# A decoder layer's unit loop: compact head norms, side work dealt over all units, page products in halves

## The chip, the cores and the metric

One core of a Trainium2 chip runs the whole program. The metric is the device time in microseconds; the median of three runs of the kernel before is 2857.15 us.

## The reference

One inference step of a hybrid decoder layer, on 512 prompt tokens and on 8 sample tokens, each with 2048 past tokens in a paged cache. The parts that matter here, shortened:

```
q, k, v, z, xbc, dt = split(rmsnorm(x) @ w_in)
# head group A: 8 heads, two softmax maps each
w = softmax(s[0] + alibi) - lam * softmax(s[1] + alibi)
o = w @ v
o = o * rsqrt(mean(o*o over the 128 columns of a head) + 1e-5) * w_subln * 0.8
# sample tokens: the same with keys and values gathered by page_table
# head group B: 16 heads of a state space mixer
xbc = silu(conv_b + sum(xbc shifted * conv_w))        # 12 tiles of 128 channels
dt = softplus(dt + dt_bias);  y = ssd_scan(xbc, dt)
y = rmsnorm_by_group((y + d_skip * x) * silu(z)) * w_ssm_norm
h = x + concat(o, y) @ w_out;  h = h + relu(rmsnorm(h) @ w_up)**2 @ w_down
```

After it come a gated embedding and a final norm.

## The kernel before

Activations lie transposed: features on the 128 partitions, the 512 + 8 tokens as columns. Every large projection is a stream of weight slabs (SyncE loads 512 KB, ScalarE makes the high part, VectorE the low part, TensorE multiplies three products; lines 1166 to 1192), and such streams fill most of the time before and after the part that is changed. Each engine's program is written out by hand, in order; between engines there are counting semaphores only. What an engine issues behind a wait is therefore late with it.

The part that is changed is the unit loop. A unit is one head and one block of 128 queries: u = 4 h + q, 32 units, and unit q of a head has q + 1 blocks of keys. Each engine has its own loop over steps s, and in step s:

- TensorE (lines 1360 to 1411): the scores of unit s for both maps (`scores`), the product of one group of four value pages of the sample tokens (`page_values(s + 4)`), the transposes of the weights of unit s - 2 (`turn`), in every fourth step the values of a head (`values`, s % 4 == 3) and the sum of squares over its columns (`head_sum`, s % 4 == 1).
- VectorE (lines 1932 to 1979): bias and maximum of unit s (`biased`), inverse sums of unit s - 1 (`inverse`), the difference of the two maps of unit s - 2 (`weights`), the placing of page weights (`place`), and side work: the taps of the convolution (`taps`, three operations), the products of SiLU (`silu`), pieces of the step-size computation (`dt_step`), and in steps with s % 4 == 3 the head norm (`head_norm`: a reciprocal of 128x512, then a multiply).
- ScalarE (lines 730 to 778): exponentials of unit s, the scale of the second map (s - 1), the copy of the transposed weights (s - 3), the first term of a tap, sigmoids in pairs, and for the head norm a copy, a square and the root (`head_root`, s % 4 == 2). Exp, Sigmoid and Sqrt each need another table.
- SyncE (lines 500 to 518): four value pages of 512 KB for each group, into three buffers in turn, each once `page_values` has freed it (semaphore `s_vu`); after group 27 the stored z rows are loaded back over one of the buffers, and the last four groups use the other two.

The head's sum, root and inverse are of all 512 tokens, the same on each of the 128 partitions: `ones` times the squares spreads the sum over them. PSUM bank 5 holds the head's values, then its sum; `values` of the next head waits for the root (`n_rt`). From step 32 on TensorE also turns the x rows of the scan (lines 1392 to 1408), which `x_rows` scales. Behind the loop come the scan's products; GpSimd's first large task there waits for x rows. The order of side work is one list of steps in each engine's loop, such as `if 4 <= s < CT + 4: taps(s - 4)` with CT = 12.

Of the kernel before, what the change touches and what calls it, by code (L numbers as in the profile page):

```python
# [23 lines left out]
P = 128  # L24
# [71 lines left out]
def build(nc, d, d_out):  # L96
    ctx = ExitStack()
    with ctx:
# [9 lines left out]
        def sb(name, shape, dt, where, delta=0):  # L108
            return nc.alloc_sbuf_tensor_at(name, [P] + shape, dt, offset=off[where] + delta)[:]
# [38 lines left out]
        rsum = const("rsum", [3, 2])  # L148
        halfs = const("halfs", [2])

        xt = sb("xt", [QB, D_MODEL], F32, "PJ")
# [88 lines left out]
        wnew = sb("wnew", [P], F32, "XX", 17664)  # L240
        oacc = sb("oacc", [AW], F32, "WL", 4096)
        yb = sb("yb", [4, SEQ], F32, "WL")
# [158 lines left out]
        def _(sp):  # L401
# [110 lines left out]
            sp.wait_ge(a_t, UN)  # L512
            sp.wait_ge(n_o, NH - 1)
            for t in range(2):
# [67 lines left out]
        def _(act):  # L582
# [142 lines left out]

            def head_root(h, q_=hq, bank=5, n=SEQ):
                act.wait_ge(n_s, h + 1)
                A(q_[:, 0:n], ps[:, bank, 0:n], ACT.Sqrt, bias=epsc[:, 1:2], scale=1.0 / P).then_inc(n_rt, 1)

            for s in range(UN + 7):  # L730
                if s < UN:
                    a_exp(s)
                if 1 <= s <= UN:
                    a_second(s - 1)
                if 3 <= s < UN + 3:
                    a_wcopy(s - 3)
                if s >= 8 and s % QB == 0:
                    h = s // QB - 2
                    a_out(h)
                    if h:  # L740
                        act.wait_ge(n_o, h)
                    A(hq if h < NH - 1 else hq7, ps[:, 5, :], ACT.Square).then_inc(n_q, 1)
                if 8 <= s < UN + 4 and s % QB == 2:
                    head_root(s // QB - 2)

                if s == 7:
                    act.wait_ge(d_v, 1)
                    A(sp5[1][0:NSH], sp5[1][0:NSH], ACT.Exp, scale=-1.0).then_inc(d_s, 1)
                    A(hcol[0:NSH, 2:3], hcol[0:NSH, 1:2], ACT.Exp).then_inc(d_s, 1)
                if s == 9:  # L750
                    act.wait_ge(d_v, 2)
                    A(sp5[3][0:NSH], sp5[2][0:NSH], ACT.Ln).then_inc(d_s, 1)
                if s == 31:
                    act.wait_ge(e_t, 3)
                    act.wait_ge(s_dor, 2)
                    A(decb, ps[:, 7, 256:320].rearrange("p (h c) -> p h c", c=QB), ACT.Exp).then_inc(e_dx, 1)
                if s == 32:
                    act.wait_ge(e_c, 4)
                    A(dsk, dsk, ACT.Exp).then_inc(e_dx, 1)
                if s == 37:  # L760
                    for g in range(2):
                        act.wait_ge(e_t, g + 4)
                        A(btok[:, :, g, :], ps[:, 6 + g, :].rearrange("p (c n) -> p c n", c=QB), ACT.Copy)\
                            .then_inc(e_bc, 1)
                if s == 15:
                    act.wait_ge(d_v, 3)
                    A(ecat[0:NSH, 0:NB], sp5[4][0:NSH, SEQ:T], ACT.Exp).then_inc(d_s, 1)
                if 3 <= s < CT + 3:
                    a_tap(s - 3)
                if s % 2 == 0 and 6 <= s < CT + 6:  # L770
                    a_sigmoid(s - 6)
                    a_sigmoid(s - 5)
                if s % 2 == 0 and 24 <= s < 32:
                    a_sigmoid(CT + s - 24)
                    a_sigmoid(CT + s - 23)
                if s == 4:
                    act.wait_ge(c_dv, 1)
                    A(csr, pj[:, TX:TX + CT, SEQ:T], ACT.Sigmoid).then_inc(c_de, 1)
# [51 lines left out]
            act.wait_ge(f_y, NSH)  # L830
            act.wait_ge(n_o, NH + 1)
            for t in range(NH):
# [301 lines left out]
        def _(pe):  # L1134
# [135 lines left out]

            def page_values(n):

                pe.wait_ge(s_wz, n + 2)
                pe.wait_ge(s_vp[V_SET[n]], 64 * (V_TURN[n] + 1))
                w0 = 8 - 8 * (n // PAGES)
                for f in range(2):
                    for j in range(4):
                        last = mm(ps[32 * j:32 * j + 32, 6 + f, :], zpad[:, n % 2, j, w0:w0 + 32],  # L1278
                                  vpage[V_SET[n]][:, j, f * 512:(f + 1) * 512],
                                  start=False, stop=(n == 4 * NB - 1))  # L1280
                last.then_inc(s_vu, 1)

# [61 lines left out]
            def values(h):  # L1344
                pe.wait_ge(a_wt, 4 * (h + 1))
                if h >= 1:
                    pe.wait_ge(n_rt, h)
                for k in range(QB):
# [5 lines left out]

            def head_sum(h, q_=hq, bank=5, n=SEQ):

                pe.wait_ge(n_q, h + 1)
                mm(ps[:, bank, 0:n], ones, q_[:, 0:n], start=True, stop=True).then_inc(n_s, 1)

            for s in range(UN + 5):  # L1360
                if s < UN:
                    scores(s)
                if s < UN - 4:
                    page_values(s + 4)
                if 2 <= s < UN + 2:
                    turn(s - 2)
                if 7 <= s < UN + 5 and s % QB == 3:
                    values(s // QB - 1)
# [40 lines left out]
                if s >= 9 and s % QB == 1:  # L1409
                    pe.wait_ge(a_oc, s // QB - 1)  # L1410
                    head_sum(s // QB - 2)

# [231 lines left out]
        def _(dve):  # L1644
# [287 lines left out]
            for s in range(UN + 7):  # L1932
# [4 lines left out]
                if 2 <= s < UN + 2:  # L1937
                    weights(s - 2)
                if s + 5 < 4 * NB:
                    place(s + 5)  # L1940
# [9 lines left out]
                if s == 5:  # L1950
                    dve.wait_ge(c_de, 1)
                    link(tt(xnew, xnew, csr, ALU.mult))
                if 4 <= s < CT + 4:
                    taps(s - 4)
                if s % 2 and 7 <= s < CT + 7:
                    silu(s - 7)
                    silu(s - 6)
                if s % 2 and 25 <= s < 33:
                    silu(CT + s - 25)
                    silu(CT + s - 24)  # L1960
                if s in (6, 8, 10, 12, 13, 15):
                    dt_step((6, 8, 10, 12, 13, 15).index(s))
                if s == 28:
# [8 lines left out]
                if s == 31:  # L1972
                    columns()
                if 33 <= s < 37:
                    for t in (2 * (s - 33), 2 * (s - 33) + 1):
                        x_rows(t)
                if 8 <= s < UN + 4 and s % QB == 3:
                    h = s // QB - 2
                    head_norm(h, pj[:, TQ + h, 0:SEQ], hq)
            for g in range(2):  # L1980
# [23 lines left out]
            for s in range(10):  # L2004
                if s in (1, 2):
                    if s == 2:
                        dve.wait_ge(n_o, NH + 1)
                    lo(SL_OUT + s - 1)
# [240 lines left out]
```

## Time and profile before

| what | value |
|---|---|
| median of 3 runs | 2857.15 us (2853.06 to 2857.38) |
| the profiled execution's own time | 2856.58 us |
| its span, first to last instruction | 2854.8 us |
| TensorE busy | 2687.3 us, 94% |
| VectorE busy | 1332.4 us, 47% |
| ScalarE busy | 777.8 us, 27% |
| mean granted clock of TensorE | 0.971 |
| bytes moved by the transfers | 396.42 MB |

The unit loop runs from 603.5 us (the first scores) to some 824 us of the span. Shares over the whole span say little of it, since TensorE's projections are outside; the views below are cut by time.

### The profile page before, as it was taken

How to read it: one execution, taken by the hardware profiler on the slowest of the kernel's cores; microseconds unless marked ns; L12 is line 12 of the kernel's file. 1: busy time of each engine (PE TensorE's matmuls, PEld its weight loads, DVE VectorE, ACT ScalarE, POOL GpSimd, SP SyncE). 2: the span in 40 equal slices, each digit the busy share in tenths (PEclk: the TensorE clock that was granted, in tenths of full speed). 3: DMA queues.
4: the chain of work that ended last, by engine and by line, in shares of the span. 5: the costliest groups of instructions: out<-in, count | busy, mean ns of one | idle time of the engine just before them, and what ended most of it. 6: DMA issues, size and time to landing. Idle time of an engine off the chain costs nothing.

```text
span 2854.8 us, 50050 instructions
## 1 busy us (share of the span) xinstructions
PE 2687.3 (94%) x21661; PEld 2563.3 (90%) x21661; DVE 1332.4 (47%) x1501; ACT 777.8 (27%) x967; POOL 585.9 (21%) x290
## 2 busy tenths in 40 slices
PE   7999999966767999999999999999999999999998
PEld 7999999922245999999999999999999999999998
DVE  4277777629668323433333333343343333336433
ACT  3111111137643213222222222222222222223222
POOL 0098999200036010100000000001000000002322
PEclk9999999989867999999999999999999999999999
DMA  4388898398713222333333333323333233322233
GB/s 131 111 282 269 281 300 287 121 372 347 287 52 109 92 81 77 102 97 97 104 97 97 96 97 104 97 91 110 97 103 98 90 103 97 102 91 88 90 96 113
DMA packets 294895, 396.42 MB, mean 139 GB/s; under 512 B 14773, under 2 KB 256051, under 8 KB 292982
## 3 DMA queue, kind: packets, MB, share of 16 engines
q1 hardware_dynamic: 271688, 380.23, 40.8%
q10 hardware_dynamic: 22990, 13.01, 1.5%
q8 instruction: 170, 2.79, 0.4%
q14 instruction: 47, 0.39, 0.0%
HBM read 377.71 MB, written 15.58 MB: 138 GB/s over the span
## 4 chain that ended last, share of the span: by engine, by line
PE 80%; DVE 7%; POOL 5%; DMA 4%; issue 2%; ACT 1%; SPq 1%; ACTq 0%; DVEq 0%; POOLq 0%
PE ps L1178 25%; PE ps L1180 25%; PE ps L1183 25%; POOL kpage L1027 3%; DMA kpage<-in_cache_k 1%; DMA vpage<-in_cache_v 1%; DVE wl L1653 1%; PE ps L1278 1%; POOL dl L1072 1%; DVE hq L1868 1%; PE ps L1541 1%; DVE yb L1847 1%; DVE se L1810 1%; POOL bx L1080 1%; DMA xs<-in_x_sample 0%
## 5 line engine op out<-in xcount | busy, mean ns | idle before, releaser
L1178 PE MATMUL ps<-uh,wh 128*128 128x260 f32 x4512 | 1184.8, 284 | 19.3 <-DVE wl L1653 13.8
L1180 PE MATMUL ps<-ul,wh 128*128 128x260 f32 x4512 | 1180.7, 283 | 0.0
L1653 DVE TENSOR_TENSOR wl<-raw,wh 128x1024 fp32r<-128x1024 f32 (+1 forms) x418 | 579.8, 1387 | 1248.0 <-ACT wh L607 1247.9
L607 ACT ACTIVATE wh<-raw 128x1024 fp32r<-128x1024 f32 (+1 forms) x418 | 440.7, 1055 | 1803.8 <-PE ps L1183 1758.2
L1183 PE MATMUL ps<-uh,wl 128*128 128x260 f32 x4512 | 907.9, 283 | 0.0
L1178 PEld LDWEIGHTS ps<-uh,wh 128*128 128x128 f32 x4512 | 853.4, 189 | 21.8 <-DVE wl L1653 10.1
L1180 PEld LDWEIGHTS ps<-ul,wh 128*128 128x128 f32 x4512 | 851.5, 189 | 0.0
L1183 PEld LDWEIGHTS ps<-uh,wl 128*128 128x128 f32 x4512 | 696.6, 189 | 0.0
L1178 PE MATMUL ps<-hh,wh 128*128 128x260 f32 x2048 | 536.6, 283 | 0.0
L1180 PE MATMUL ps<-hl,wh 128*128 128x260 f32 x2048 | 534.5, 282 | 0.0
L1183 PE MATMUL ps<-hh,wl 128*128 128x260 f32 x2048 | 410.6, 282 | 0.0
L1027 POOL TENSOR_TENSOR kpage<-kpage,qbc 128x1024 f32<-128x1024 f32 x128 | 356.4, 2817 | 157.8 <-DMA kpage<-in_cache_k 157.5
L1178 PEld LDWEIGHTS ps<-hh,wh 128*128 128x128 f32 x2048 | 385.7, 188 | 2.5 <-DVE pj L2134 2.5
L1180 PEld LDWEIGHTS ps<-hl,wh 128*128 128x128 f32 x2048 | 385.3, 188 | 0.0
L1183 PEld LDWEIGHTS ps<-hh,wl 128*128 128x128 f32 x2048 | 314.6, 188 | 0.0
L1101 POOL TENSOR_TENSOR stm<-stm,ecol 128x1024 f32<-128x1024 f32 x8 | 16.2, 2029 | 1272.1 <-DMA stm<-in_state_ssm 1092.4
L1720 DVE TENSOR_REDUCE sc<-kpage 128x16 f32<-128x1024 f32 x128 | 154.5, 1213 | 75.4 <-POOL kpage L1027 75.4
L2134 DVE TENSOR_TENSOR pj<-pj,ps 128x1040 f32<-128x1040 f32 x128 | 157.5, 1230 | 0.0
L1087 POOL TENSOR_TENSOR acc<-acc,sq 128x520 f32<-128x520 f32 x20 | 27.0, 1351 | 443.9 <-ACT sq L856 190.4
L1278 PE MATMUL ps<-vpage,zpad 128*32 128x512 f32 x512 | 71.1, 677 | 39.5 <-DMA vpage<-in_cache_v 37.0
L1278 PEld LDWEIGHTS ps<-vpage,zpad 128*32 128x32 f32 x512 | 15.7, 117 | 77.1 <-issue 68.5
L1340 PEld LDWEIGHTS ps<-ident,se 128*128 128x128 f32 x80 | 10.7, 168 | 68.7 <-DVE se L1824 61.2
(333 smaller groups left out, 1532.1 us busy)
## 6 DMA issues: line engine op xcount, KB each, us to landing
kpage<-in_cache_k SPq DMA_DIRECT2D x128, 512.0 KB, 4.8
vpage<-in_cache_v SPq DMA_DIRECT2D x128, 512.0 KB, 5.9
raw<-in_w_up SPq DMA_DIRECT2D x128, 512.0 KB, 3.7
raw<-in_w_down SPq DMA_DIRECT2D x128, 512.0 KB, 3.4
raw<-in_w_in SPq DMA_DIRECT2D x88, 512.0 KB, 4.6
raw<-in_w_out SPq DMA_DIRECT2D x32, 512.0 KB, 3.5
raw<-in_w_ple_gate SPq DMA_DIRECT2D x32, 512.0 KB, 3.4
xt<-in_x_prompt SPq DMA_DIRECT2D x8, 1024.0 KB, 9.1
```

The source lines that it names most:

```text
L607: A(wh[:, c % 2, 0:elems], raw[:, c % 2, 0:elems], ACT.Copy).then_inc(hi_ready, 1)
L1027: pool.tensor_tensor(kpage[:, s], kpage[:, s], qbc[:, b], ALU.mult).then_inc(s_km, 1)
L1072: pool.tensor_tensor(dl[h % 4], dl[h % 4], cbt[:, g], ALU.mult).then_inc(f_m, 1)
L1080: pool.tensor_tensor(bx, stt[:, t % 2], bcc[:, t // 4], ALU.mult).then_inc(g_c, 1)
L1178: mm(ps[:, bank + 2 * m + f, 0:HALF], h_, xh[:, f * HALF:(f + 1) * HALF], start=st, stop=False)
L1180: mm(ps[:, bank + 2 * m + f, 0:HALF], h_, xl[:, f * HALF:(f + 1) * HALF], start=False, stop=False)
L1183: z = mm(ps[:, bank + 2 * m + f, 0:HALF], l_, xh[:, f * HALF:(f + 1) * HALF], start=False, stop=en)
L1278: last = mm(ps[32 * j:32 * j + 32, 6 + f, :], zpad[:, n % 2, j, w0:w0 + 32], vpage[V_SET[n]][:, j, f * 512:(f + 1) * 512], start=False, st ...
L1541: mm(ps[:, b + f, a0 - f * HALF:a1 - f * HALF], x_, ident[:, a0 - lo_c:a1 - lo_c], start=False, stop=False)
L1653: tt(wl[:, c % 2, 0:elems], raw[:, c % 2, 0:elems], wh[:, c % 2, 0:elems].bitcast(F32), ALU.subtract).then_inc(lo_ready, 1)
L1720: dve.tensor_reduce(sc[:, pg // PAGES, pg % PAGES, :], kpage[:, pg % 4].rearrange("p (c n) -> p c n", n=DK), AX, ALU.add)\
L2134: tt(x_, x_, group_view(g + j), ALU.add).then_inc(group_free, 1)
```

## The change

Four things are done.

1. The head norms of heads 0 to 6 go by tokens instead of by spread rows. TensorE sums the squares into four columns (tokens on partitions; `token_sums_of_head`, four products with one column), ScalarE takes the root of 128x4 and VectorE its reciprocal (`hrc`, in steps with s % 4 == 2), TensorE spreads the four columns over the partitions by a product with the identity (`inverse_spread`, s % 4 == 3), and VectorE multiplies from PSUM. `n_o` now counts two for each of these heads and `n_s` too. `values` of the next head waits for the multiply. Head 7 and the sample tokens keep the old way.
2. Side work is dealt out: a tap every second step from 4 to 26 (before: every step from 4 to 15), two SiLU products every fourth step from 9 on (before: every second step from 7), the step-size pieces in steps 5, 9, 13, 17, 21, 25 (before: 6, 8, 10, 12, 13, 15). The z sigmoids go in fours in steps 30 and 32 of ScalarE, their products in fours in steps 31 and 32 of VectorE (before: in pairs in steps 24 to 30 and 25 to 31).
3. Each page product is cut in two halves of 512 value columns, one ahead of `turn` and one behind it.
4. A buffer (`oacc`) moves to other space, since the taps' buffer is used for longer.

```
+            def token_sums_of_head(h):
+                pe.wait_ge(n_q, h + 1)
+                for q in range(QB):
+                    last = mm(ps[:, 5, q:q + 1], hq[:, q * P:(q + 1) * P], ones[:, 0:1], start=True, stop=True)
+                last.then_inc(n_s, 1)
+            def inverse_spread(h):
+                pe.wait_ge(n_o, 2 * h + 1)
+                for q in range(QB):
+                    last = mm(ps[:, 5, q * P:(q + 1) * P], hrc[:, q:q + 1].to_broadcast([P, P]), ident,
+                              start=True, stop=True)
+                last.then_inc(n_s, 1)
             def values(h):
                 pe.wait_ge(a_wt, 4 * (h + 1))
                 if h >= 1:
-                    pe.wait_ge(n_rt, h)
+                    pe.wait_ge(n_o, 2 * h)
...
             for s in range(UN + 5):          # TensorE
                 if s < UN:
                     scores(s)
+                if 11 <= s < UN + 4 and s % QB == 3:
+                    inverse_spread(s // QB - 2)
                 if s < UN - 4:
-                    page_values(s + 4)
+                    page_values(s + 4, (0,))
                 if 2 <= s < UN + 2:
                     turn(s - 2)
+                if s < UN - 4:
+                    page_values(s + 4, (1,))
...
                 if s >= 9 and s % QB == 1:
                     pe.wait_ge(a_oc, s // QB - 1)
-                    head_sum(s // QB - 2)
+                    token_sums_of_head(s // QB - 2)
...
                 if 8 <= s < UN + 4 and s % QB == 2:          # ScalarE
-                    head_root(s // QB - 2)
+                    act.wait_ge(n_s, 2 * (s // QB) - 3)
+                    A(hrc, ps[:, 5, 0:QB], ACT.Sqrt, bias=epsc[:, 1:2], scale=1.0 / P).then_inc(n_rt, 1)
-                if 3 <= s < CT + 3:
-                    a_tap(s - 3)
-                if s % 2 == 0 and 6 <= s < CT + 6:
-                    a_sigmoid(s - 6)
-                    a_sigmoid(s - 5)
-                if s % 2 == 0 and 24 <= s < 32:
-                    a_sigmoid(CT + s - 24)
-                    a_sigmoid(CT + s - 23)
+                if s % 2 and 3 <= s < 2 * CT + 3:
+                    a_tap(s // 2 - 1)
+                if s % QB == 0 and 8 <= s < 2 * CT + 8:
+                    a_sigmoid(s // 2 - 4)
+                    a_sigmoid(s // 2 - 3)
+                if s in (30, 32):
+                    for j in range(4):
+                        a_sigmoid(CT + 2 * (s - 30) + j)
...
+                if 8 <= s < UN + 4 and s % QB == 3:          # VectorE
+                    h = s // QB - 2
+                    o_ = pj[:, TQ + h, 0:SEQ]
+                    dve.wait_ge(n_s, 2 * h + 2)
+                    stt_(o_, o_, gcol[:, G_SUB:G_SUB + 1], ps[:, 5, :], ALU.mult, ALU.mult).then_inc(n_o, 1)
                 if s + 5 < 4 * NB:
                     place(s + 5)
-                if 4 <= s < CT + 4:
-                    taps(s - 4)
-                if s % 2 and 7 <= s < CT + 7:
-                    silu(s - 7)
-                    silu(s - 6)
-                if s % 2 and 25 <= s < 33:
-                    silu(CT + s - 25)
-                    silu(CT + s - 24)
-                if s in (6, 8, 10, 12, 13, 15):
-                    dt_step((6, 8, 10, 12, 13, 15).index(s))
+                if s % 2 == 0 and 4 <= s < 2 * CT + 4:
+                    taps(s // 2 - 2)
+                if s % QB == 1 and 9 <= s < 2 * CT + 9:
+                    silu((s - 9) // 2)
+                    silu((s - 7) // 2)
+                if s in (31, 32):
+                    for j in range(4):
+                        silu(CT + 4 * (s - 31) + j)
+                if s in (5, 9, 13, 17, 21, 25):
+                    dt_step(s // 4 - 1)
-                if 8 <= s < UN + 4 and s % QB == 3:
-                    h = s // QB - 2
-                    head_norm(h, pj[:, TQ + h, 0:SEQ], hq)
+                if 8 <= s < UN + 4 and s % QB == 2:
+                    dve.wait_ge(n_rt, s // QB - 1)
+                    dve.reciprocal(hrc, hrc).then_inc(n_o, 1)
...
-            sp.wait_ge(n_o, NH - 1)          # SyncE, ahead of the state loads
+            sp.wait_ge(n_o, 2 * NH - 2)
```

## Rows read from the trace of the kernel before

**Rows 1.** the page's forty slices, busy tenths: VectorE, transfers

```profile
DVE  4277777629668323433333333343343333336433
...
DMA  4388898398713222333333333323333233322233
```

**Rows 2.** busy time by stretch: PE, PEld, DVE, ACT, POOL, clock, transfer share, GB/s

```profile
590.00:680.00 90.00, 58.36 (x333) 20.81 (x329) 51.97 (x152) 50.20 (x103) 0.00 (x0) 0.81 1.02 414
680.00:740.00 60.00, 40.21 (x245) 14.44 (x237) 50.26 (x131) 40.86 (x87) 0.00 (x0) 0.89 0.78 283
740.00:775.00 35.00, 23.55 (x134) 8.27 (x137) 17.35 (x59) 22.69 (x45) 0.00 (x0) 0.90 0.93 362
775.00:812.00 37.00, 24.91 (x120) 14.96 (x112) 22.47 (x54) 22.05 (x45) 0.00 (x0) 0.63 0.00 1
```

**Rows 3.** what SP's queue waited for, 560 to 830 us

```profile
SPq L473 <- PE ps L1278: 38.6, 10, 7.8
```

**Rows 4.** timeline, page products of units 11 and 27: start, us

```profile
668.08 1.92 PE L1278 MATMUL ps<-vpage,zpad 128*32 128x512 f32 x16 [0.81 <-DMA vpage<-in_cache_v]
...
774.52 1.92 PE L1278 MATMUL ps<-vpage,zpad 128*32 128x512 f32 x16 [1.84 <-DMA vpage<-in_cache_v]
```

**Rows 5.** timeline, starts of scores (L1331) and what VectorE did

```profile
678.65 0.80 PE L1331 MATMUL ps<-pj 64*128 64x128 f32 x4
...
685.64 3.38 DVE L1892 RECIPROCAL sp<-sp 16x520 f32<-16x520 f32 x1
...
722.55 0.92 PE L1331 MATMUL ps<-pj 64*128 64x384 f32 x4
...
731.82 0.49 PE L1331 MATMUL ps<-pj 64*128 64x128 f32 x4
...
733.95 0.29 DVE L1810 CUSTOM_DVE_ANT_0 se<-ps,alibi 128x128 f32<-128x128 f32 x1
...
740.33 0.92 PE L1331 MATMUL ps<-pj 64*128 64x384 f32 x4
...
778.90 0.49 PE L1331 MATMUL ps<-pj 64*128 64x128 f32 x4
```

**Rows 6.** VectorE lines: ns min/median/max, first and last start

```profile
L1868 DVE RECIPROCAL hq<-hq x9: 539/3344/3347, 677.1 to 853.1; 128x512 f32<-128x512 f32 x8, 128x64 f32<-128x64 f32 x1
...
L1871 DVE SCALAR_TENSOR_TENSOR pj<-pj,gcol,hq x9: 752/752/971, 680.5 to 853.7; 128x512 f32<-128x512 f32 x8, 128x64 f32<-128x64 f32 x1
...
L1860 DVE TENSOR_TENSOR pj<-yb,eb x12: 683/686/689, 652.6 to 720.8; 128x512 f32<-128x512 f32 x12
...
L1847 DVE SCALAR_TENSOR_TENSOR yb<-pj,cwcol,yb x36: 743/749/752, 631.6 to 705.0; 128x511 f32<-128x511 f32 x12, 128x510 f32<-128x510 f32 x12, 128x509 f32<-128x509 f32 x12
```

**Rows 7.** TensorE: values, head sum, 128x128 products; one-column products

```profile
776.65 2.32 PE L1349 MATMUL ps<-wt,vtok 128*128 128x512 f32 x8
...
764.77 1.02 PE L1358 MATMUL ps<-hq,ones 128*128 128x512 f32 x2
...
824.96 1.95 PE L1415 MATMUL ps<-pj 128*128 128x128 f32 x16
...
L1626 PE MATMUL ps<-ones,acc x8: 344/352/352, 2837.2 to 2838.6; 128*128 128x1 f32 x8
```

**Rows 8.** ScalarE's table loads ahead of z sigmoids (L724)

```profile
L724 ACT ACT_TABLE_LOAD  x4: 1283/1283/1283, 757.4 to 800.2; - x4
```

**Rows 9.** timeline around steps 28 and 31 to 35

```profile
782.51 0.90 PE L1340 MATMUL ps<-ident,se 128*128 128x128 f32 x3 [3.11 <-DVE se L1824]
...
811.15 0.16 DVE L1818 RECIPROCAL rsum<-sums 128x2 f32<-128x2 f32 x1
...
811.59 0.72 ACT L682 ACTIVATE se<-se,rsum 128x512 f32<-128x512 f32 x1 [5.13 <-DVE rsum L1819]
...
813.43 0.27 ACT L759 ACTIVATE dsk<-dsk 128x64 f32<-128x64 f32 x1
...
823.12 1.28 DVE L1913 TENSOR_TENSOR xd<-ps,dtk 128x512 f32<-128x512 f32 x2
```

More of the change, by code:

```diff
@@ L149, in build @@
         halfs = const("halfs", [2])
+        hrc = const("hrc", [QB])
         xt = sb("xt", [QB, D_MODEL], F32, "PJ")
@@ L240, in build @@
         wnew = sb("wnew", [P], F32, "XX", 17664)
-        oacc = sb("oacc", [AW], F32, "WL", 4096)
+        oacc = sb("oacc", [AW], F32, "WH", 4096)
         yb = sb("yb", [4, SEQ], F32, "WL")
@@ L724, in a_sigmoid, with head_root @@
                     A(eb[:, j % 4], pj[:, TZ + j - CT, :], ACT.Sigmoid).then_inc(c_e, 1)
-            def head_root(h, q_=hq, bank=5, n=SEQ):
-                act.wait_ge(n_s, h + 1)
+            def head_root(h, q_, bank, n=SEQ):
+                act.wait_ge(n_s, h + NH)
                 A(q_[:, 0:n], ps[:, bank, 0:n], ACT.Sqrt, bias=epsc[:, 1:2], scale=1.0 / P).then_inc(n_rt, 1)
@@ L740, in _ @@
                     if h:
-                        act.wait_ge(n_o, h)
+                        act.wait_ge(n_o, 2 * h)
                     A(hq if h < NH - 1 else hq7, ps[:, 5, :], ACT.Square).then_inc(n_q, 1)
                 if 8 <= s < UN + 4 and s % QB == 2:
-                    head_root(s // QB - 2)
+                    act.wait_ge(n_s, 2 * (s // QB) - 3)
+                    A(hrc, ps[:, 5, 0:QB], ACT.Sqrt, bias=epsc[:, 1:2], scale=1.0 / P).then_inc(n_rt, 1)
                 if s == 7:
@@ L749, in _ @@
                     A(hcol[0:NSH, 2:3], hcol[0:NSH, 1:2], ACT.Exp).then_inc(d_s, 1)
-                if s == 9:
+                if s == 11:
                     act.wait_ge(d_v, 2)
@@ L764, in _ @@
                             .then_inc(e_bc, 1)
-                if s == 15:
+                if s == 22:
                     act.wait_ge(d_v, 3)
                     A(ecat[0:NSH, 0:NB], sp5[4][0:NSH, SEQ:T], ACT.Exp).then_inc(d_s, 1)
-                if 3 <= s < CT + 3:
-                    a_tap(s - 3)
-                if s % 2 == 0 and 6 <= s < CT + 6:
-                    a_sigmoid(s - 6)
-                    a_sigmoid(s - 5)
-                if s % 2 == 0 and 24 <= s < 32:
-                    a_sigmoid(CT + s - 24)
-                    a_sigmoid(CT + s - 23)
+                if s % 2 and 3 <= s < 2 * CT + 3:
[6 more added lines that the diff above has]
+                        a_sigmoid(CT + 2 * (s - 30) + j)
                 if s == 4:
@@ L830, in _ @@
             act.wait_ge(f_y, NSH)
-            act.wait_ge(n_o, NH + 1)
+            act.wait_ge(n_o, 2 * NH)
             for t in range(NH):
@@ L1269, in _, with page_values @@
                 last.then_inc(s_rt3, 1)
-            def page_values(n):
+            def page_values(n, fs=(0, 1)):
                 pe.wait_ge(s_wz, n + 2)
@@ L1275, in page_values @@
                 w0 = 8 - 8 * (n // PAGES)
-                for f in range(2):
+                for f in fs:
                     for j in range(4):
@@ L1280, in page_values @@
                                   start=False, stop=(n == 4 * NB - 1))
-                last.then_inc(s_vu, 1)
+                if fs[-1] == 1:
+                    last.then_inc(s_vu, 1)
             pe.wait_ge(s_vso, 1)
@@ L1353, in _, with head_sum @@
             pe.wait_ge(s_vso, 3)
-            def head_sum(h, q_=hq, bank=5, n=SEQ):
+            def head_sum(h, q_, bank, n=SEQ):
                 pe.wait_ge(n_q, h + 1)
                 mm(ps[:, bank, 0:n], ones, q_[:, 0:n], start=True, stop=True).then_inc(n_s, 1)
+            def token_sums_of_head(h):
[9 more added lines that the diff above has]
+                last.then_inc(n_s, 1)
             for s in range(UN + 5):
@@ L1973, in _ @@
                     columns()
+                if s == 33:
+                    dve.wait_ge(c_m, JOBS)
                 if 33 <= s < 37:
@@ L2006, in _ @@
                     if s == 2:
-                        dve.wait_ge(n_o, NH + 1)
+                        dve.wait_ge(n_o, 2 * NH)
                     lo(SL_OUT + s - 1)
```

## The prediction

> **What bounds the kernel now.** I read the page's forty slices first [rows 1]. The edits all lie in slices 9 to 12, the unit loop, the only stretch where VectorE reaches nine tenths and the transfers eight at the same time. What counts there is which engine is full when, so next came the busy time by stretches [rows 2]. From 590 to 680 us the transfers run at 414 GB/s with a share above 1: the value pages arrive as fast as they can, and no engine's work is on the path. From 680 to 740 VectorE is busy 50.3 of 60 us and the transfers fall to 283 GB/s. From 740 to 775 they are back at 362. From 775 no page is left, and TensorE works at a granted clock of 0.63. So the loop has three parts with three limits, and the reader is to see that VectorE's time is worth something in the second and third alone. The waits of SP's queue say the same from the other side: 38.6 us in which page loads waited for a page product to free a buffer [rows 3].
>
> The page products of units 11 and 27 start at 668.1 and 774.5 us [rows 4]: sixteen more page groups in 106.4 us, 6.7 each. How fast could the transfers bring them? Between 680 and 775 they moved 60 x 283 + 35 x 362 = 29.7 MB [rows 2]; at 414 GB/s that takes 71.6 us instead of 95. So the last group can't land before about 752, and 22 to 23 us is all that this part can give back, whatever VectorE saves.
>
> **Part 1, compact head norms.** Per head 0 to 6 the reciprocal of 128x512 (3.34 us, [rows 6]) goes; one of 128x4 stands in for it, about 0.16 us as the other small ones, and the multiply of 0.75 us stays [rows 6], now reading PSUM. Seven times 3.2 us is 22 us of VectorE, of which five fall before unit 28. Added on TensorE: four products with one column each, in place of the sum, whose two instructions take 1.02 us. The nearest row has such products (two instructions each) at 0.29 to 0.35 us, eight of them within 1.8 us, at 1.2 GHz [rows 7], hence 0.9 to 1.8; I take 1.0, no change. Then four 128x128 products with the identity: eight such, as sixteen instructions, took 1.95 us [rows 7], so 1.0 us. They run after the scores of the fourth unit, while TensorE would wait for VectorE's softmax, so I cost them at nothing; without that cover 7 us over the loop. On ScalarE the root shrinks by 0.4 us, its table loads stay. The next head's values now wait for the multiply, which VectorE does right after the weights; turn and half a page product cover its 0.75 us.
>
> **Part 2, side work dealt out.** Twelve taps of 3 x 0.75 us, the SiLU products of 0.69 [rows 6] and the step-size work stood in units 4 to 17. Now a tap comes every second unit to 26, two products and one step-size piece at every fourth. Units 4 to 11 gain nothing by it (the transfers bound them), but what moves out of them must fit behind 16 to 26. It does if a tap with the placing, 2.4 us, fits between the weights of one unit and the scores of the next: transposes 0.4 (three took 0.90 us at the low clock, [rows 9]), half a page product 0.96 [rows 4], scores and their way to VectorE 1.0 [rows 5], together 2.4. That is even, with nothing over. The long step-size pieces (unit 17 gets a reciprocal of 3.38 us, [rows 5]) stick out by some 4 us in all. ScalarE's sigmoids each cost a table load there and back, 1.28 us each [rows 8]; their number to unit 28 is nearly the same, and ScalarE's 40.9 us between 680 and 740 [rows 2] are 4.5 for each of the nine units there, under 5; I add 2 us for the uneven ones.
>
> **Part 3, halves.** Before, all of the page product (1.92 us) ran between scores and transposes, under the softmax on VectorE. The second half now stands between the transposes and the next scores, and TensorE's order is fixed. In a light unit that is 0.96 us on the cycle; bounds 0 (transposes come earlier than before and it is hidden by taps) and 0.96 in each of sixteen units, 15.4 us. Four units with hardly a side task took 740.33 - 722.55 = 17.8 us [rows 5], one of them late by the reciprocal: the scores of 731.82 were read at 733.95, usually 0.67 after, so 1.5 late. After: 17.8 - 1.5 + 3.8 = 20.1 us for four units, 5.03 each. By bytes one group needs 2.1 MB / 414 GB/s = 5.07 us. The two limits stand on top of each other, which is why I take the upper bound.
>
> **The sum.** Unit 11's product starts at 668.1 as before (it waits for its transfer). Then two halves, transposes and the values of the head (2.32, [rows 7]), 0.96 + 0.3 + 0.96 + 2.3 + 0.2, so unit 12's scores start at 672.8 instead of 678.65 [rows 5]. Sixteen units of 5.03 us, 80.5, and 4 + 2 us make 759.3; the transfers allow 752 + 4.5 = 756.5. I take 760 where 778.90 was [rows 5]: **-19 us**, bounds -22.4 and 0 (all taps stick out, 8 x 2.3).
>
> Units 28 on: unit 28's bias no longer waits for the reciprocal, -1.3. In unit 31 the reciprocal (-3.3) goes and two more z products come (+1.3): -2. Then the z sigmoids. Four are in ScalarE's unit 32, behind the scale, two copies, the head's square and a small exponential, which took it from 811.59 to 813.70 [rows 9], and behind a table load: 0.4 + 2.1 + 1.3 + 4 x 0.6 = 6.3 us after VectorE's small inverse. VectorE waits for them inside unit 32, and behind that wait are the weights of unit 31, their transposes, the values of head 7 and all x rows. By rows: from the small inverse at 811.15 to the last x rows at 824.4, 13.25 us [rows 9], with a reciprocal of 3.3 us in it. After, weights at +7.5, two x rows to +9, x turns to +11, root, inverse, spread and multiply to +13.8, values to +16.3, the last turns and x rows to +18.7: **+5.4**. Bounds: 0, if ScalarE runs ahead, and +7. Sum of this part +2 us.
>
> Nothing else is touched on the path. POOL's first task waits for x rows, SP's state loads for the count of head norms that is now 14, at the same place; both move with the loop. So -19 + 2 = -17 against the profiled execution's 2856.6 us, which is 0.6 below the median of the runs: **2840 us**.
>
> A rule to weigh: in unit 32 the rows give a loss, since ScalarE stands idle there for 5.1 us in any case [rows 9] and its table loads are off the path. The Trainium skill, ScalarE: Activation LUTs, section Table sets: the hidden batching unit, says to gather activations by table set, as each change of set costs a load. By it, making four pairs of z sigmoids two groups is a gain; the trace has each load at 1.28 us, and by the rule alone the sum would be rival (c)'s.
>
> **The rivals.** (a) The cycle is longer than the transfers: TensorE waits for VectorE, VectorE for ScalarE, and the 2.4 against 2.4 us doesn't close. With 5.6 us per unit, sixteen units cost 9 us more: 2849. For it speaks that the slack is nil; against it that the buffers of three groups even out single late units. Chance 0.17. (b) The clock. From 775 to 812 TensorE was busy 24.9 us at 0.63 [rows 2], three quarters of the time at 1.2 GHz; up to 782.5 it had stood idle for 3.1 us behind a reciprocal [rows 9]. If the smoother units keep 2.4 GHz, some 7 us of this go: 2833. Against it: without pages TensorE has little work there in any case. Chance 0.13. (c) Batching wins: four pairs of z sigmoids became two groups, two pairs of loads of 1.28 us fall away [rows 8], 5.1 us, and VectorE finds the sigmoids done: 2840 - 5.4 - 5.1, 2830. Against it speaks ScalarE's idle time, 5.1 us just there [rows 9]. Chance 0.07. (d) Slower, by one mechanism: the order of TensorE chains everything. If neither taps nor halves overlap, units 12 to 27 go from 100.3 us to 100.3 - 5 x 3.2 + 4 x 2.3 (four more taps) + 15.4 = 109, 8.6 more, and with the end 2867. It decides once these units take over 100.3 / 16 = 6.3 us each, where I forecast 5.0. Against it: taps are VectorE's and halves TensorE's, and they run side by side by construction. Chance 0.08. What is left, 0.55, is the forecast, with 2834 to 2846 around it. That the change takes no time off because the transfers bound the loop anyway isn't possible by more than the cap above: they stood idle for 23 us.
>
> **How the numbers follow.** 0.2% is 5.7 us, about what a measurement of this kernel can tell from no change. Faster by more: 0.54 of the forecast, (b), (c) and 0.13 of (a), 0.87. Within it: 0.04 of (a) and 0.01 each of the forecast and (d), 0.06. Slower: the rest of (d), 0.07. The range: low end the cap of 22.4 with no loss at the end and part of the clock's gain, 2828; high end 10 us from the units and 6 lost at the end, 2853.
>
> **What would show it.** Right: the transfers' share near 1 from 680 to about 750; the last page product near 755; 3.3 us reciprocals only for head 7; score starts 5.0 us apart; VectorE waiting 4 us or more for a sigmoid on the pj tile in unit 32; from unit 28 on nearly as long as before. Wrong: transfer share still under 0.9 after 680 with VectorE idle (then TensorE's chain is the limit, (a) or (d)), a granted clock near 1 after 775 (b), or no wait for the z sigmoids (c).

## The result: a third of the forecast gain

The changed kernel takes 2851.68 us (median of 20 runs, 2843.67 to 2855.27) where the kernel before takes 2857.08 (20 runs); the ratio is 0.9977, interval 0.9971 to 0.9983. That is 5.4 us faster, where 17 were forecast. The profiled execution of the changed kernel took 2847.1 us with a span of 2845.3, so between the two profiled executions the difference is 9.5 us. The stretches below explain that difference. The profiled execution was the fourth fastest of twenty; the other 4.1 us, between 9.5 and 5.4, stand in no profile, and their cause is open.

The changed kernel's forty slices, the lines that answer to [rows 1]:

```profile
DVE  4277777627668224333334333333333333346433
...
DMA  4388898499623222332333233323333333322233
```

The transfers' busy tenths, 9 and 9 in slices 9 and 10 and 6 in slice 11 where it was 9, 8 and 7: they end sooner. By stretch (columns as in [rows 2]):

```profile
590.00:680.00 90.00, 59.88 (x367) 19.16 (x358) 43.16 (x155) 45.46 (x103) 0.00 (x0) 0.87 1.03 415
680.00:740.00 60.00, 48.40 (x301) 19.36 (x302) 45.88 (x132) 45.79 (x96) 0.00 (x0) 0.94 0.97 367
740.00:775.00 35.00, 24.72 (x143) 11.40 (x141) 22.79 (x73) 22.75 (x48) 0.00 (x0) 0.88 0.58 211
775.00:812.00 37.00, 26.08 (x137) 20.79 (x137) 16.27 (x43) 20.74 (x41) 4.10 (x4) 0.61 0.00 0
```

From 680 to 740 us the transfers' share went from 0.78 to 0.97 and their rate from 283 to 367 GB/s, while VectorE fell from 50.3 to 45.9 us busy. From 775 to 812 the clock is 0.61, where it was 0.63 in [rows 2]. SP's queue waits for page products for less time, 27.9 us against 38.6 [rows 3]:

```profile
SPq L474 <- PE ps L1280: 27.9, 16, 5.5
```

The loop has to be cut in two to read the result. Unit 12's scores start at 673.52 us (678.65 in [rows 5]), unit 28's at 767.02 (778.90), and the last x rows end at 815.8 us (824.4 in [rows 9]). So 11.9 us had been won at unit 28, and 8.6 were left at the end of the loop: units 28 on take 48.8 us where they took 45.5.

**The cycle of four units.** The changed kernel's timeline of units 12 to 15, TensorE and those who release it (start, duration; L1334 scores, L1343 transposes, L1280 half a page product, L1367 token sums, L1374 the spread, L1352 values; L746 the root on ScalarE; on VectorE L2008 the small reciprocal, L1832 bias and maximum, L1846 the weights):

```profile
673.52 0.49 PE L1334 MATMUL ps<-pj 64*128 64x128 f32 x4
...
675.79 0.55 PE L1343 MATMUL ps<-ident,se 128*128 128x128 f32 x3 [0.79 <-DVE se L1846]
...
676.27 1.06 PE L1280 MATMUL ps<-vpage,zpad 128*32 128x512 f32 x8
...
677.26 0.70 PE L1334 MATMUL ps<-pj 64*128 64x256 f32 x4
...
680.11 0.66 PE L1343 MATMUL ps<-ident,se 128*128 128x128 f32 x4 [1.15 <-DVE se L1846]
...
680.70 1.07 PE L1280 MATMUL ps<-vpage,zpad 128*32 128x512 f32 x8
...
681.70 1.05 PE L1367 MATMUL ps<-ones,hq 128*128 128x1 f32 x8
...
682.68 0.92 PE L1334 MATMUL ps<-pj 64*128 64x384 f32 x4
...
686.89 1.13 PE L1334 MATMUL ps<-pj 64*128 64x512 f32 x4
...
687.25 1.28 ACT L746 ACT_TABLE_LOAD   x1
...
688.54 0.26 ACT L746 ACTIVATE hrc<-ps,epsc 128x4 f32<-128x4 f32 x1
...
688.84 0.18 DVE L2008 RECIPROCAL hrc<-hrc 128x4 f32<-128x4 f32 x1 [0.94 <-ACT hrc L746]
688.96 0.69 DVE L1832 CUSTOM_DVE_ANT_0 se<-ps,alibi 128x512 f32<-128x512 f32 x1
...
689.07 1.16 PE L1374 MATMUL ps<-ident,hrc 128*128 128x128 f32 x8 [1.05 <-DVE hrc L2008]
...
690.16 1.07 PE L1280 MATMUL ps<-vpage,zpad 128*32 128x512 f32 x8
...
690.70 0.47 DVE L1846 SCALAR_TENSOR_TENSOR se<-se,rsum 128x256 f32<-128x256 f32 x1
...
691.23 0.44 PE L1343 MATMUL ps<-ident,se 128*128 128x128 f32 x2
...
691.60 1.06 PE L1280 MATMUL ps<-vpage,zpad 128*32 128x512 f32 x8
...
692.60 2.42 PE L1352 MATMUL ps<-wt,vtok 128*128 128x512 f32 x8
...
694.95 0.49 PE L1334 MATMUL ps<-pj 64*128 64x128 f32 x4
```

Two things are to be seen. Behind each set of transposes stands half a page product of 1.06 us, and the next scores only behind that. And in unit 15 the scores are done at 688.0, but the spread starts at 689.07: it waits for VectorE's small reciprocal, that waits for ScalarE's root, and the root stands behind a table load which itself stands behind the copies of the step. The same wait holds VectorE: its reciprocal is written ahead of unit 15's bias, so the bias starts only at 688.96, behind 0.94 us of idle time, and the weights for the next transposes are out at 691.17. Spread and half product end at 691.23, so the two ways to the transposes are equally long, and both begin with the wait for the root.

The four units take 3.74, 5.42, 4.21 and 8.06 us, 21.43 together. Units 8 to 11 and units 20 to 23 take 21.41 each; units 16 to 19 take 25.3, with the long step-size reciprocal among them, and units 24 to 27 take 25.4, with waits for pages. From 672 to 742 us no page product waits for its pages, which speaks against the transfers as what makes the period; g2 below tests it. The forecast was 20.1 us for four such units, with the transfers' 20.3 on top.

The waits of the loop name the same (total, times, longest):

```profile
DVE hrc L2008 <- ACT hrc L746: 9.1, 7, 3.3
...
DVE pj L1885 <- ACT eb L725: 3.6, 1, 3.6
```

**The end.** Timeline of steps 32 and 33, ScalarE's z sigmoids (L725), VectorE's z products (L1885), the weights of unit 31 (L1846) and their transposes:

```profile
797.65 1.28 ACT L725 ACT_TABLE_LOAD   x1
798.95 2.21 ACT L725 ACTIVATE eb<-pj 128x520 f32<-128x520 f32 x4
799.61 2.53 DVE L1885 TENSOR_TENSOR pj<-pj,eb 128x520 f32<-128x520 f32 x4 [3.60 <-ACT eb L725]
...
802.06 0.75 DVE L1846 SCALAR_TENSOR_TENSOR se<-se,rsum 128x512 f32<-128x512 f32 x1
...
802.87 1.12 PE L1343 MATMUL ps<-ident,se 128*128 128x128 f32 x4 [5.26 <-DVE se L1846]
```

VectorE stands idle for 3.60 us until the first z sigmoid is out, then makes four products, and only behind them come the weights of unit 31, 6.7 us after those of unit 30 at 795.40.

### The profile page after: what moved, and what is told of

Read it like the earlier page. It is cut to its first block, busy times and chain, and to the rows that moved or that the text cites. A ratio compares the mean times of both kernels' runs of the same rounds, so it can differ in the third digit from the quotient of the medians.

```text
span 2845.3 us, 50273 instructions
## 1 busy us (share of the span) xinstructions
PE 2697.8 (95%) x21759; PEld 2573.8 (90%) x21759; DVE 1307.7 (46%) x1501; ACT 772.4 (27%) x965; POOL 586.1 (21%) x290
## 4 chain that ended last, share of the span: by engine, by line
PE 84%; DVE 5%; POOL 3%; DMA 3%; issue 2%; SPq 1%; ACT 1%; ACTq 0%; DVEq 0%; POOLq 0%
PE ps L1180 26%; PE ps L1182 26%; PE ps L1185 26%; POOL kpage L1029 2%; PE ps L1280 1%; DMA vpage<-in_cache_v 1%; DMA kpage<-in_cache_k 1%; DVE wl L1675 1%; PE ps L1563 1%; POOL dl L1074 1%; DVE se L1832 1%; PE ps L1352 0%; PE ps L1334 0%; DMA xs<-in_x_sample 0%; SPq L470 0%
## 5 line engine op out<-in xcount | busy, mean ns | idle before, releaser
L1280 PE MATMUL ps<-vpage,zpad 128*32 128x512 f32 x512 | 75.0, 670 | 30.3 <-DMA vpage<-in_cache_v 30.2
L1343 PEld LDWEIGHTS ps<-ident,se 128*128 128x128 f32 x80 | 9.8, 156 | 57.2 <-DVE se L1846 54.1
L1832 DVE CUSTOM_DVE_ANT_0 se<-ps,alibi 128x128 f32<-128x128 f32 (+3 forms) x64 | 28.9, 489 | 70.5 <-PE ps L1334 70.2
```

The lines of the kernel that those rows point to most:

```text
L1832: dve.tensor_tensor_reduce(se[:, u % 3, c, 0:n], ps[:, (2 * u + c) % 3, 0:n], alibi[:, x0:x0 + n], 1.0, LOW, ALU.add, ALU.max, nmx[:, u % ...
```

## The experiments

Twelve kernels ran, each on a chip beside the kernel before, g3 in a single run and the others in several. Differences of whole times are of medians; the kernel before, run beside them, had medians of 2857.6 us (e1 to e4), 2857.8 (f1 to f4) and 2858.5 (g1 to g4), and where a difference is to the kernel before it is to the one of these that ran beside. Two durations are read from each profile: from unit 12's first scores to unit 28's, and from there to the end of the last x rows. They leave out what comes before unit 12: the loop's first scores start anywhere from 601.8 to 607.5 us in these profiles.

| kernel | median us | ratio to before, interval | units 12 to 27 | unit 28 on |
|---|---|---|---|---|
| before | 2857.1 | 1 | 100.3 | 45.5 |
| changed | 2851.7 | 0.9977 (0.9971 to 0.9983) | 93.5 | 48.8 |
| e1 whole page product | 2848.0 | 0.9968 (0.9956 to 0.998) | 95.2 | 46.1 |
| e2 z sigmoids earlier | 2842.3 | 0.9946 (0.9933 to 0.996) | 94.0 | 41.1 |
| e3 root first | 2847.1 | 0.9963 (0.995 to 0.9977) | 91.7 | 48.9 |
| e4 old norm | 2853.1 | 0.9982 (0.9973 to 0.9991) | 93.5 | 50.5 |
| f1 root first, z earlier | 2837.7 | 0.9926 (0.9913 to 0.994) | 93.1 | 39.4 |
| f2 the same, whole product | 2838.9 | 0.9925 (0.9911 to 0.9938) | 89.3 | 39.4 |
| f3 halves alone | 2864.8 | 1.0027 (1.0018 to 1.0036) | 106.9 | 43.3 |
| f4 dealt out alone | 2848.1 | 0.9965 (0.9952 to 0.9979) | 89.3 | 52.2 |
| g1 compact norm alone | 2847.3 | 0.9962 (0.9948 to 0.9975) | 95.4 | 38.6 |
| g2 changed, light pages | 2840.2 | 0.9932 (0.9917 to 0.9948) | 89.9 | 48.8 |
| g3 f2 with light pages | 2829.7, one run | | 88.0 | 39.5 |
| g4 dealt out, z earlier, old norm | 2842.8 | 0.9949 (0.9936 to 0.9963) | 89.7 | 47.0 |

The theory to test: TensorE's written order sets the units from 12 on, through the half behind the transposes and the spread behind the root; behind unit 28 it is the z sigmoids. Its rivals: the transfers still hold the loop, or the halves pay for themselves.

**e1, whole page product.**

```
-                    page_values(s + 4, (0,))
+                    page_values(s + 4)
...
-                if s < UN - 4:
-                    page_values(s + 4, (1,))
```

> The changed kernel with the page product whole again ahead of the transposes. Chain theory (TensorE's order sets the units; a half behind the transposes costs 0.9 us in three of four units, 0.2 in the fourth): a group of four units falls from 21.4 us to the 20.3 that the transfers need; the loop is 4 to 6 us shorter than with halves, some 2846 us. Rival (the halves let the transposes start earlier and pay for themselves): equal to the changed kernel or up to 4 us slower. Rival (transfers bound the loop): no difference.

2848.0 us, 3.7 below the changed kernel; the two intervals overlap, so for this kernel alone a small gain is likely and not shown. Unit 12 took 2.75 us instead of 3.74, as expected. But the fourth unit took 11.1 us instead of 8.06, and the group 23.8 where 20.3 was expected. Its stretch and rows of its units 14 and 15, transposes, scores, spread and whole page product:

```profile
680.00:740.00 60.00, 45.65 (x289) 20.45 (x285) 45.75 (x136) 45.60 (x93) 0.00 (x0) 0.89 0.93 355
```

```profile
687.78 0.33 PE L1343 MATMUL ps<-ident,se 128*128 128x128 f32 x1 [1.87 <-DVE se L1844]
688.04 1.13 PE L1334 MATMUL ps<-pj 64*128 64x512 f32 x4
...
691.21 2.08 PE L1374 MATMUL ps<-ident,hrc 128*128 128x128 f32 x8 [2.04 <-DVE hrc L2006]
...
693.21 3.48 PE L1280 MATMUL ps<-vpage,zpad 128*32 128x512 f32 x16
```

The same spread took 1.16 us in the changed kernel and the same product 1.92 at 2.4 GHz. TensorE had stood idle for 1.87 us up to 687.8, waiting for the weights of unit 12, and after 1.4 us of work for 2.04 up to 691.2, waiting for the root's reciprocal, and ran at 1.2 GHz behind that; from 680 to 740 the granted clock is 0.89 against 0.94. The Trainium skill, TensorE: Matmul & The Clock Gate, section HAM oscillation — how this bites in real kernels, describes a loop in which a wait for a transfer behind each group of products brings the clock down. This trace agrees in that a wait between products comes before the lower clock, with the durations above; here the waits are for VectorE and ScalarE, not for transfers.

**e2, z sigmoids earlier.**

```
-                if s in (30, 32):
+                if s in (29, 30):
                     for j in range(4):
-                        a_sigmoid(CT + 2 * (s - 30) + j)
+                        a_sigmoid(CT + 4 * (s - 29) + j)
...
-                if s in (31, 32):
+                if s in (30, 31):
                     for j in range(4):
-                        silu(CT + 4 * (s - 31) + j)
+                        silu(CT + 4 * (s - 30) + j)
```

> The changed kernel with the two groups of z sigmoids in steps 29 and 30 of ScalarE and their products in 30 and 31 of VectorE, so none in step 32. Stall theory: VectorE's wait of 3.6 us in step 32 goes and its 2.5 us of products move ahead; weights of unit 31 come 4 to 6 us earlier, the whole 3 to 5 us shorter than the changed kernel. Rival (the end of the loop is bound elsewhere, by the half clock of TensorE or by GpSimd): less than 1 us.

2842.3 us, 9.4 below the changed kernel, with intervals apart. Units 12 to 27 are unchanged (94.0 us); unit 28 on takes 41.1 us instead of 48.8. So by the profiles the place of the z sigmoids costs 7.7 us, and by the medians more than the 3 to 5 expected: the wait is 3.6 and the products 2.5; what makes the rest was not taken apart.

**e3, root first.**

```
             for s in range(UN + 7):          # ScalarE
+                if 8 <= s < UN + 4 and s % QB == 2:
+                    act.wait_ge(n_s, 2 * (s // QB) - 3)
+                    A(hrc, ps[:, 5, 0:QB], ACT.Sqrt, ...).then_inc(n_rt, 1)
                 if s < UN:
                     a_exp(s)
```

> The changed kernel with ScalarE's root of a head ahead of the exponentials of the same step instead of behind the copies. Chain theory: VectorE's wait for the root (0.94 us a head, 9.1 in all) goes, the spread product follows the scores at once, the fourth unit falls from 8.1 to 7.1 us: 4 to 7 us shorter than the changed kernel over seven heads. Rival (exponentials delayed by the table loads hold the softmax): no gain, or up to 4 us slower.

The same three lines go from their old place behind the copies.

2847.1 us, 4.5 below the changed kernel. In its profile unit 15 takes 7.3 us (689.91 to 697.18) instead of 8.06 and the whole group 20.6:

```profile
691.07 1.16 PE L1374 MATMUL ps<-ident,hrc 128*128 128x128 f32 x8
...
691.18 0.69 DVE L1832 CUSTOM_DVE_ANT_0 se<-ps,alibi 128x512 f32<-128x512 f32 x1 [0.17 <-PE ps L1334]
...
693.47 0.44 PE L1343 MATMUL ps<-ident,se 128*128 128x128 f32 x2 [0.25 <-DVE se L1846]
```

The spread now stands right behind the scores, and TensorE still waits 0.25 us for the weights behind it: with the root in time the spread costs nothing. The two intervals still overlap, so the medians alone show the gain as likely; the shorter group stands in the profile.

**e4, old norm.** The kernel before with parts 2, 3 and 4 of the change.

> The kernel before with side work dealt out and halves, but the old head norm with its reciprocal of 128x512. Chain theory: VectorE idles 3.2 us in each fourth unit while TensorE makes the values, so the reciprocal is nearly hidden up to unit 28 and the compact norm with its wait for the root buys nothing there: the loop to unit 28 within 3 us of the changed kernel; behind it the reciprocals of steps 31 and 35 cost 3 to 6 us. Total 0 to 6 us above the changed kernel. Rival (22 us of VectorE saved are what made the gain): 10 us or more above the changed kernel, at or above the kernel before.

2853.1 us, 1.4 above the changed kernel, with overlapping intervals. Units 12 to 27 take 93.5 us with the old norm and 93.5 with the new one. So in the changed kernel the compact norm buys nothing ahead of unit 28: the reciprocal of 3.34 us lies where VectorE waits for the values and the next scores anyway (3.15 us idle ahead of unit 16). Up to unit 23 the old norm is even 2.7 us shorter (65.4 us against 68.2), since it has no wait for the root; units 24 to 27, where pages are waited for, take that back.

**f1 and f2, the two edits together, with halves and without.**

> The changed kernel with both of the edits that paid: the root ahead of the exponentials, and the z sigmoids in steps 29 and 30. Halves kept. The two lie in different stretches (units 11 to 27, and 28 on), so additive: 9.4 + 4.6 us below the changed kernel, 2838 us; groups of four units of 20.3 to 20.7 us, which is the transfers' limit. Rival (run-to-run starts of the loop hide the root's part): 2842, no better than the z edit alone.

> The same two edits with the page product whole ahead of the transposes. Clock theory (with the product whole TensorE idles in one piece of 2 us before and behind the root, its clock falls to 1.2 GHz in the fourth unit, and that eats what the other three save; the root first removes the gap): clock above 0.93 from 590 to 740 us, 2 to 5 us below the same kernel with halves. Rival (transfers already bound that one): within 1 us of it. Rival (halves are needed to keep the clock whatever the root does): clock at 0.89 or less from 680 to 740 us and 0 to 4 us slower.

f1 takes 2837.7 us and f2 2838.9. f1 is 14.0 below the changed kernel, as the sum of e2 and e3 says, and 20.1 below the kernel before; it is the fastest of those that compute everything, together with f2. Between the two the medians show no difference. Their profiles do: f2's units 12 to 27 take 89.3 us, with the transfers' share at 1.03 and the granted clock at 1.00 from 680 to 740 us, f1's 93.1. But f2's five runs fall into two groups: two, the profiled one among them, took 2831.7 and 2831.8 us at a mean granted clock of 0.973, and three took 2838.9 to 2840.3 at 0.971. f1's lie between 2836.9 and 2840.5. So one profile shows whole products keeping the clock once the idle time ahead of the root is gone; whether they keep it in the three slower runs is open, and with it whether halves are worth something as a guard of the clock.

**f3, halves alone** and **f4, dealt out alone**, each on the kernel before.

> The kernel before with the halves alone. Chain theory: units 12 to 17 are VectorE's (taps, reciprocals, step sizes) and take a half in their idle time on TensorE; the light units 18 to 27 lose 0.9 us each where no transfer is waited for, some 5 us; the whole 0 to 6 us slower than the kernel before. Rival (earlier transposes help, or less idle time keeps the clock): 1 to 5 us faster.

> The kernel before with the side work dealt out alone: old norm, whole page product. With the run that had halves and the old norm this shows the halves without the norm. If the halves keep the clock: 680 to 740 us at a lower clock than the 0.94 of the changed kernel, and slower than 2853 us, the run with halves. If the halves only cost: 3 to 5 us below that run.

f3 takes 2864.8 us: the halves alone make the kernel before 7.0 us slower, a little more than expected. f4, which has the moved buffer too, takes 2848.1 us: dealing out alone gives 9.7 us and is 5.0 below the same with halves (e4). Here are the stretch from 680 to 740 us of f4 and, from 672 to 742 us, the waits of its page products for their pages:

```profile
680.00:740.00 60.00, 41.76 (x263) 15.61 (x265) 58.28 (x142) 49.70 (x105) 0.00 (x0) 0.98 1.03 414
...
PE ps L1278 <- DMA vpage<-in_cache_v: 11.2, 8, 4.7
```

A transfer share of 1.03 at 414 GB/s with VectorE 58.3 of 60 us busy: this is the loop that the forecast had described, held by the transfers, and at a clock of 0.98 with whole products. Its last page product starts at 756.80 us. But its unit 28 on takes 52.2 us, the longest of all, with old reciprocals and late z sigmoids in one. The profile is of the fastest of f4's five runs, and here too the clock goes with the time: two runs at 2843.7 and 2844.6 us with a mean clock of 0.973 and 0.972, three at 2848.1 to 2853.0 with 0.966 to 0.968.

**g1, compact norm alone.**

> The kernel before with the compact head norms alone: side work crowded as before, whole page product. Theory: the reciprocals of 3.3 us stand on VectorE's chain there (three of them in units 12 to 17 and in the light units 19 and 23 partly), so here the norm does pay: 5 to 12 us faster than the kernel before. It pays only as long as VectorE is the limit, so the parts are not additive. Rival (the norm is worth its 1.4 us whatever else is done, the root's wait being as long as the reciprocal): within 3 us of the kernel before.

2847.3 us, 11.2 below the kernel run beside it, at the upper end of what was expected: the norm alone gives more than the whole change. By the profiles it gains 4.9 us in units 12 to 27 and 6.9 behind unit 28, where the reciprocals of steps 31 and 35 go and the z sigmoids stand in their old pairs.

**g2 and g3, light pages.** From group 5 on half the columns of each value page are loaded.

```
+                    hs = NH if u < 5 else NH // 2
-                    sp.dma_start(vpage[V_SET[u]][:, j, :], ...[bass.ds(idx, 1)]
+                    sp.dma_start(vpage[V_SET[u]][:, j, 0:hs * P], ...[bass.ds(idx, 1)][:, :, 0:hs]
```

> The changed kernel with half the columns of each value page loaded from group 5 on (the other half of the sample tokens' values is then wrong; all instructions stay). Chain theory: units 12 to 28 stay at 90 to 93 us from the first to the last scores, since TensorE's order sets them; only units 4 to 11 shorten, from 5.6 us each to 5.35. Rival (transfers still hold the loop after the change): units 12 to 28 fall to 80 us or less.

> The kernel with root first, z sigmoids early and whole page products, with the same light pages. Its groups of four units were at 20.2 us with the transfers' share at 1.03. If transfers bound it: units 12 to 28 fall from 89.3 to 76 to 82 us. If a chain bounds it: they stay above 86.

g2's stretch and the starts of its units 12 and 16:

```profile
680.00:740.00 60.00, 48.51 (x299) 19.80 (x299) 44.04 (x127) 44.07 (x94) 0.00 (x0) 0.94 0.68 212
```

```profile
671.65 0.49 PE L1335 MATMUL ps<-pj 64*128 64x128 f32 x4
...
693.08 0.49 PE L1335 MATMUL ps<-pj 64*128 64x128 f32 x4
```

The transfers move 212 GB/s instead of 367, and the group of units 12 to 15 takes 21.43 us, to the hundredth what it takes with whole pages. Units 12 to 27 fall only from 93.5 to 89.9 us, nearly all of it in the last four units (25.4 to 21.8 us), where the changed kernel waits for its last pages. Units 4 to 11, ahead of them, fell from 45.1 to 41.4 us, more than expected. So the transfers don't hold the changed kernel's units 12 to 23; its own chain does. g3 keeps 88.0 us, above the 86 that were named for a chain; but its clock fell (0.89 from 680 to 740), so that one run shows no clean limit.

**g4, dealt out and z earlier, old norm.**

> The kernel before with side work dealt out and the z sigmoids in steps 29 and 30; old norm, whole products. If the norm is worth nothing once the work is dealt: 2838 to 2841 us, like the best kernel of the study. If the reciprocals of steps 31 and 35 stand behind the earlier weights: 3 to 6 us more, 2843 to 2846.

2842.8 us, at the low end of the second case: 5.1 above f1 and 3.9 above f2, which is this kernel with the compact norm and the root first. Units 12 to 27 take 89.7 us (f2 89.3), unit 28 on 47.0 against 39.4. With the side work dealt out and without halves, all that the compact norm is worth lies behind unit 28.

## Why the prediction was wrong

**What bounds the kernel** was right: three stretches with three limits. f4 reaches the transfers' limit in the second, and its last page product at 756.8 us stands close to the 752 that was worked out for the last landing.

**Part 1, the norm.** "22 us of VectorE" was right and was worth little in the sum, since the sum took the cycle from TensorE. That the spread products cost nothing under the softmax holds too, once the root is in time (e3). What failed is that they, and VectorE's next bias with them, wait for a root that ScalarE makes late. That wait had no term in the sum. It is 0.94 us on VectorE and 1.05 on TensorE in unit 15, and putting the root first takes 0.8 us off the group of four; e3's median is 4.5 us lower.

**Part 2, dealing out.** Right for the taps: those of step 12 end at 678.05, and unit 13's bias starts at 678.10, 0.84 us behind its scores, where 0.66 is usual. Step 17's long reciprocal makes unit 18's bias 2.8 us late, TensorE runs at 1.2 GHz behind the gap, and units 16 to 19 are 3.9 us longer than their neighbours, where 4 in all were taken.

**Part 3 and the cycle.** The step that failed is the cycle of TensorE's order, put at 5.03 us a unit, just below the transfers' 5.07, so that the halves came out as free. It is 5.36 us, 21.43 for four units where 20.1 was worked out. 0.8 of these 1.3 us are the wait for the root, the term put at nothing. Of the other 0.5, the halves are a part: they were taken at 0.96 us each and last 1.06, with their successor 1.0 behind their start; what the rest is no run shows. Three pairs of kernels give the price of the halves: +7.0 us on the kernel before (f3), +5.0 on the dealt out one (e4 against f4), +3.7 on the full change (against e1). Only the first is a difference well outside the intervals; the other two point the same way, and f1 beside f2 shows none. No median shows them to pay.

**The sum to unit 28** was -19 us, and the profiled executions show -11.9. Of the 7.1 us missing, 5.3 are the cycle (16 units of 0.33 us more). About 1.9 are in units 24 to 27, which are 3.9 us longer than the cycle, where 2 were taken for uneven units: the chain before them has put the pages off, and the page products wait for them. **Behind unit 28** the forecast was +2 us and the profiles show +3.3, with the right mechanism, which was undersized: the stall that was put at 5.4 us is 7.7 by e2, and g1 shows 6.9 gained by the norm alone. That makes -8.6 at the end of the loop and -9.5 over the profiled executions; the median's 4.1 us on top of that are the part of the miss that stays open.

**One of the named signs misled.** A share of the transfers near 1 from 680 us on was to show the forecast right. It is 0.97 in the changed kernel, and yet the transfers don't hold it: they move 367 GB/s in that stretch, not 414, and g2 has the same period at a share of 0.68. The sign that told was the other one, score starts 5.0 us apart. Where the transfers do hold the loop, in f4, the page products are seen waiting for their pages.

**The rivals.** (a), a cycle above the transfers', in which TensorE waits for VectorE and VectorE for ScalarE, is what happened, with 2849 us worked out for it at 5.6 us a unit where 5.36 was measured; it had a chance of 0.17. (b) didn't: the clock from 775 us is 0.61. (c) didn't: the group of four sigmoids is waited for. The Trainium skill, ScalarE: Activation LUTs, section Table sets: the hidden batching unit, asks to gather activations by set. This case's runs differ from what the rule alone would give: four pairs spread over steps 24 to 30 (g1, 38.6 us from unit 28 on) come out shorter than two groups of four in steps 30 and 32 (changed, 48.8) and than groups in steps 29 and 30 (e2, 41.1). VectorE's wait for a sigmoid is 0.5 us in g1 and 3.6 in the changed kernel. Only the changed kernel and e2 differ in nothing else, so how much the pairs by themselves are worth isn't shown. (d) didn't: units 12 to 27 take 93.5 us, where it had 109. f3, with the halves alone, takes 106.9 there.

**The parts aren't additive.** Norm alone -11.2, dealing alone -9.7, both without halves (e1) -9.6, both with halves -5.4. The likely reading is that each of the first two takes VectorE's work off units 12 to 17 until the next limit, and there is one gap of 22 us for both. And dealing out moves the z sigmoids to where they cost what the norm wins: f4's units from 28 on take 6.7 us more than those of the kernel before, g1's 6.9 less.

## What to carry to other kernels

Where engines run fixed orders side by side, compute the period of each engine's order with its waits, not its busy time, and leave a margin over the transfers' period before calling anything hidden: two limits within 1% of each other are one miss away. Work cut in pieces to fit a gap costs its full length wherever a piece stands between a dependent pair. A small operation on another engine (a root of 128x4 with a table load ahead of it) is as late as its place in that engine's order, so put it first in the step; and when work is dealt out, look where the last piece lands. A transfer share near 1 doesn't say that transfers hold a loop; waits of the consumers for their data do, or a run with fewer bytes.

## What the runs showed of the hardware

TensorE's granted clock fell to 1.2 GHz in the loop behind two idle times of 1.87 and 2.04 us with 1.4 us of work between them (e1), and in the changed kernel behind one of 3.42 us ahead of unit 18's transposes at 709.44; it stayed at 2.4 GHz through the changed kernel's units 12 to 15, with idle times of 0.79 to 1.15 us. Halving the value pages' bytes left the group of units 12 to 15 at 21.43 us.
